# Weights of two projections read from the inputs by both token groups, no scratch copy, two sum banks per tile

## The chip, the cores and the metric

The kernel runs on one core of one Trainium2 chip. The metric is the device time of one execution in microseconds (us). The kernel before was timed three times: 4434.47, 4440.15 and 4441.75 us, median 4440.15 us.

## The reference, cut to what matters

One layer of a hybrid decoder for 560 tokens: 32 sample tokens, 16 learned meta tokens and 512 prompt tokens, each of width 2048, all in float32. The layer has five parts:

```
p   = rmsnorm(h) @ w_in            # 2048 x 8216
o   = gated delta rule heads (8) and forgetting attention heads (8) of p
h   = h + concat(o_gdn, o_fox) @ w_out          # w_out is 2048 x 2048
q   = rmsnorm(h) @ peer_w_query                 # 2048 x 2048: 8 heads x 2 halves x 128 columns
h   = h + PEER: per head top-16 of 128 x 128 product keys, then for each token and head
          16 rows of peer_u (dot with the token, gelu) and 16 rows of peer_v (weighted sum)
```

The last part reads 128 x 2 rows of 2048 floats for each token from two tables in device memory. Every row is 8 KB.

## The kernel before, in words

The tokens are split into two groups. FIRST (tag `a`) has 256 tokens in two tiles of 128; LATER (tag `b`) has 304 tokens in tiles of 128, 128 and 48. `front` (L243) runs the same five phases for each group, one after the other: `norm`, `heads`, `out` (`mix_out`, L2000), `ffn`, `route` (L2180). A phase ends with a barrier of all engines. After LATER's route comes `rest_of_experts`, which only works off expert rows.

The expert rows are a stream of 1088 items (`Stream`, L1692). An item is one indirect DMA, issued by POOL at L1869, that gathers 128 table rows of 8 KB (1 MB) into one of the six slots of a ring (RING = 6), and one VectorE instruction that uses it: L1947 for a row of `peer_u`, L1962 for a row of `peer_v`. POOL issues item i only when VectorE has used item i - 6. The stream starts after FIRST's route and runs beside all of LATER's phases. How many items VectorE takes in each phase is a written quota (`OVERLAP`): 48 in LATER's `out`, 8 in `ffn`, 36 in `route`. A `Share` (L1966) spreads the quota evenly: in `out` there are 24 steps, so VectorE takes two items before each add of a tile, and then waits for that tile's matmuls.

`mix_out` multiplies the mixed heads with `w_out` in 8 column blocks of GW = 256. Block 0 is already in the tile `lead`, loaded at the end of `heads`. Blocks 1 to 7 come from SP's queue (L2028) into the two halves of `w`, each load 2 MB. The load of block c is issued when the matmuls of block c - 2 are done. FIRST reads a block from the input, where a row of the block is a run of 1 KB, and ScalarE's queue writes it on to `w_out_scratch` (L2064, L2067). LATER reads the scratch, where one partition's share of a block is one run of 16 KB. TensorE (L2055) does 16 products of depth 128 per tile and block, two matmul instructions for each; its sums go to one PSUM bank per tile, and VectorE adds them to `hres` (L2082). TensorE may write a tile's bank again when the add of the block before is done. After block 2's load SP also loads the gain (1 MB) and the first two query weight blocks of 128 columns (1 MB each, `Lead.load`, L189).

`route` projects with the query weights, 16 blocks of 128 columns in four 1 MB slots, two in `lead` and two in `w` (L2235, matmul L2258). FIRST reads them from the input in runs of 512 B and ScalarE's queue writes them to `w_q_scratch` (L2296); LATER reads the scratch in runs of 8 KB. For each head VectorE then finds the top 16 and takes a part of its items.

All transfers use the same 16 DMA engines. The queue names of the profile are q0 for what POOL issues, q1 for SP and q10 for ScalarE.

Of the kernel before, what the change touches and what calls it, by code (L numbers as in the profile page):

```python
# [22 lines left out]
ALU = mybir.AluOpType  # L23
# [169 lines left out]
def build(nc, ins, outs):  # L193
    with ExitStack() as ctx:
# [5 lines left out]
        def cst(name, a=0, b=None):  # L200
# [9 lines left out]
            "w_out": nc.dram_tensor("w_out_scratch", (8, P, KT, 256), F32, kind="Internal").ap(),  # L210
            "w_q": nc.dram_tensor("w_q_scratch", (2 * HEADS, P, KT, P), F32, kind="Internal").ap(),
# [379 lines left out]
def heads(nc, ins, outs, mem, scr, group, stream, quota):  # L591
# [150 lines left out]
    with ctx:  # L742
# [3 lines left out]
        def _(sp):  # L746

            def weights():
# [11 lines left out]
                for s in range(2):  # L760
                    if samples:
                        sp.wait_ge(sem[f"w_packed{s}"], 16 * ((SEGMENTS - 1 - s) // W + 1))
                    half = slice(s * KT // 2, (s + 1) * KT // 2)
                    lead.load(sp, s, lead.rows[:, s, :].rearrange("p (k c) -> p k c", c=GW),
                              ins["w_out"][0].rearrange("(k p) c -> p k c", p=P)[:, half, 0:GW] if samples
                              else scr["w_out"][0][:, half, :])
# [1233 lines left out]
def mix_out(nc, ins, mem, scr, group, stream, quota):  # L2000
# [4 lines left out]
        nc, mem["gathering"], f"out_{group.tag}", "w_in0 w_in1 w_packed0 w_packed1 lead_packed x_in group_done group_added gain_in",  # L2005
        {"w": ([P, 2, KT, GW],)}, {"acc": [P, group.n, 512]},
# [5 lines left out]
    with ctx:  # L2012
# [7 lines left out]
        def _(sp):  # L2020
            for i, (rows, source) in parts:
                sp.dma_start(hres[rows, i, :], source).then_inc(sem["x_in"], 16)
            for c in range(1, STEPS):
                if c >= 3:
                    sp.wait_ge(sem["group_done"], (c - 1) * group.n)
                    if group.samples:
                        sp.wait_ge(sem[f"w_packed{c % 2}"], 16 * ((c - 1) // 2))
                sp.dma_start(w[:, c % 2], w_out[:, :, c * GW:(c + 1) * GW] if group.samples else scr["w_out"][c]  # L2028
                             ).then_inc(sem[f"w_in{c % 2}"], 16)
                if c == 2:  # L2030
                    sp.dma_start(mem["gain"][:], ins["norm_ffn"][0].partition_broadcast(P)).then_inc(sem["gain_in"], 16)
                    sp.wait_ge(sem["group_done"], group.n)
                    if group.samples:
                        sp.wait_ge(sem["lead_packed"], 16)
                    for s in range(2):
                        lead.load(sp, s, lead.tile[:, s], w_q[:, :, s * P:(s + 1) * P] if group.samples else scr["w_q"][s])
            if group.samples:
                sp.wait_ge(sem["w_packed0"], 16 * ((STEPS - 1) // 2))
                sp.wait_ge(sem["w_packed1"], 16 * (STEPS // 2))
# [3 lines left out]
        def _(pe):  # L2043
            for c in range(STEPS):
# [30 lines left out]
        def _(dve):  # L2075
            dve.wait_ge(sem["x_in"], 16 * len(parts))
            for c in range(STEPS):
                for i, r in enumerate(group.rows):
# [3 lines left out]
                    last = nc.vector.tensor_tensor(hres[0:r, i, at], hres[0:r, i, at], acc[0:r, i, 0:GW], ALU.add)  # L2082
# [97 lines left out]
def route(nc, ins, mem, scr, group, stream, quota):  # L2180
# [12 lines left out]
        "w_in0 w_in1 w_in2 w_in3 w_packed0 w_packed1 w_packed2 w_packed3 projected0 projected1 query_copied0 query_copied1 scored0 scored1 scores_copied0 scores_copied1 "  # L2193
        "scores_read cleared dve_passed dve_order tabled marked picked indexed pool_order best_found negated exped",
        {"w": ([P, 2, KT, P],), "q": ([P, 2, N],), "q_fold": ([P, 2, P],), "sc": ([P, T, 2, KEYS],), "top": ([P, T, 2, TOPK],),
# [25 lines left out]
    def slot(j):  # L2221

        return lead.tile[:, j % 4] if j % 4 < 2 else B.w[:, j % 4 - 2]

    with ctx:
# [3 lines left out]
        def _(sp):  # L2229
            for j in range(2, 2 * HEADS):  # L2230
                if j >= 4:
                    sp.wait_ge(sem[f"projected{j % 2}"], j // 2 - 1)
                    if group.samples:
# [3 lines left out]
            if group.samples:  # L2237
                for s in range(2):
                    sp.wait_ge(sem[f"projected{s}"], HEADS - 1)
                    sp.wait_ge(sem[f"w_packed{s}"], 16 * HEADS // 2)  # L2240
                    for rows, source in token_parts(ins, LATER, s):
                        lead.load(sp, s, lead.rows[rows, s, :], source)
                for s in range(2, 4):
                    sp.wait_ge(sem[f"w_packed{s}"], 16 * HEADS // 2)

        @block.tensor
        def _(pe):
            for h in range(HEADS):
                for s in range(2):
                    j = 2 * h + s  # L2250
                    if j < 2:
                        pe.wait_ge(lead.landed[s], ready[s])
                    else:
                        pe.wait_ge(sem[f"w_in{j % 4}"], 16 * (j // 4 + (j % 4 >= 2)))
                    if h >= 1:
                        pe.wait_ge(sem[f"query_copied{s}"], h)
                    for k in range(KT):
                        last = nc.tensor.matmul(pq[s][:, 0:N], slot(j)[:, k, :], xiT[:, k, :],  # L2258
# [13 lines left out]
        def _(act):  # L2272
# [7 lines left out]
            for h in range(HEADS):  # L2280
                T = len(tiles_of(h))
                share.gelu(act, h * PARTS)
                for s in range(2):
# [10 lines left out]
                    if group.samples:  # L2294
                        j = 2 * h + s
# [196 lines left out]
```

## Time and profile before

| What | us |
|---|---|
| median of three executions | 4440.15 |
| span of the profiled execution | 4437.4 |
| VectorE busy | 3281.7 |
| TensorE matmul busy | 2369.9 |
| POOL busy | 2373.6 |
| ScalarE busy | 587.6 |

The profiled execution's time is its span plus what lies around it; the page gives no other time for it, and the span is 2.75 us under the median. The DMA engines moved 1513.70 MB in it. "Granted clock" is the share of full speed that TensorE was given in a stretch: 1.00 is the level of 2.4 GHz, 0.50 that of 1.2 GHz. The "DMA share" of a stretch is the mean busy share of the 16 engines; it can read a few hundredths above 1. In the instruction views a line with x16 is a run of 16 instructions, and the brackets tell how long the engine was idle before it and what released it.

### The profile page before, as it was taken

What the parts mean: (1) busy time and instruction counts of PE and PEld (TensorE: products, weight loads), DVE (VectorE), ACT (ScalarE), POOL (GpSimd) and SP (SyncE); (2) the same over time, 40 slices, a digit from 0 to 9 for tenths busy, and PEclk for the clock granted to TensorE, in tenths of its full rate; (3) what the DMA queues carried; (4) which work ended last, traced back from release to release, by engine and by line L of the source; (5) the groups of instructions that cost most, each with busy time, mean ns of one, the idle gap of its engine ahead of it and who ended that gap; (6) DMA issues with size and microseconds to landing.
All of it is one profiled execution on the core that took longest, in us unless ns stands there. A gap on an engine that the chain in (4) does not pass through costs nothing. (4 is left out here: it accounts for less than half of the span.)

```text
span 4437.4 us, 35313 instructions
## 1 busy us (share of the span) xinstructions
PE 2369.9 (53%) x11697; PEld 1879.6 (42%) x11697; DVE 3281.7 (74%) x4293; ACT 587.6 (13%) x1463; POOL 2373.6 (53%) x1345
## 2 busy tenths in 40 slices
PE   6999999988589999989749774100000000000000
PEld 5888888777466666666537553000000000000000
DVE  2333333305789999989876888999998899999998
ACT  2222222301112222222210011000000000000000
POOL 1001001001445555555465544888887888888886
PEclk8999999999789999999959887555555555555555
DMA  6766666487789999999999964999999999999998
GB/s 174 223 206 208 195 195 200 138 307 236 267 341 407 406 412 413 409 379 401 368 371 411 398 248 170 397 422 422 420 422 389 413 422 422 421 417 419 407 418 352
DMA packets 444573, 1513.70 MB, mean 341 GB/s; under 512 B 42684, under 2 KB 276848, under 8 KB 278488
## 3 DMA queue, kind: packets, MB, share of 16 engines
q0 software_dynamic: 161840, 1158.85, 64.4%
q1 hardware_dynamic: 269880, 251.94, 17.7%
q10 hardware_dynamic: 12672, 100.67, 5.7%
q8 instruction: 93, 1.52, 0.1%
q14 instruction: 88, 0.72, 0.0%
HBM read 1384.96 MB, written 126.21 MB: 341 GB/s over the span
## 5 line engine op out<-in xcount | busy, mean ns | idle before, releaser
L1962 DVE SCALAR_TENSOR_TENSOR ex_y<-ex_ring,ex_wt,ex_y 128x2048 f32<-128x2048 f32 x538 | 1272.2, 2365 | 102.2 <-DMA ex_ring<-in_peer_v_dram,idx_all 47.3
L1947 DVE CUSTOM_DVE_ANT_0 ex_ring<-ex_ring,ex_xi 128x2048 f32<-128x2048 f32 x544 | 1244.3, 2290 | 125.0 <-DMA ex_ring<-in_peer_u_dram,ex_idx_s 49.9
L1869 POOL DMA_INDIRECT ex_ring<-in_peer_u_dram,idx_all x384 | 791.2, 2060 | 310.8 <-DVE ex_hid L1947 207.0
L1869 POOL DMA_INDIRECT ex_ring<-in_peer_v_dram,idx_all x384 | 762.8, 1986 | 240.5 <-issue 118.3
L1901 PE MATMUL ex_fold<-ex_y,const 128*32 128x512 f32 (+1 forms) x48 | 24.9, 682 | 1113.2 <-DVE ex_y L1962 1113.2
L870 PE MATMUL heads_b_pj<-xnT_b,lead 128*128 128x304 f32 x2048 | 601.3, 431 | 15.2 <-DVE mixT_b L1539 9.4
L1901 PEld LDWEIGHTS ex_fold<-ex_y,const 128*32 128x32 f32 (+1 forms) x48 | 6.3, 137 | 1131.3 <-DVE ex_y L1962 1114.5
L1869 POOL DMA_INDIRECT ex_ring<-in_peer_u_dram,ex_idx_s x160 | 317.8, 1986 | 206.9 <-DVE ex_hid L1947 154.7
L870 PEld LDWEIGHTS heads_b_pj<-xnT_b,lead 128*128 128x128 f32 x2048 | 373.9, 195 | 126.5 <-issue 15.2
L1869 POOL DMA_INDIRECT ex_ring<-in_peer_v_dram,ex_idx_s x160 | 289.3, 1808 | 199.6 <-DVE ex_y L1962 133.1
L870 PE MATMUL heads_a_pj<-xnT_a,heads_a_w 128*128 128x256 f32 x1216 | 316.2, 398 | 1.8 <-DMA heads_a_w<-in_w_in_dram 1.8
L870 PEld LDWEIGHTS heads_a_pj<-xnT_a,heads_a_w 128*128 128x128 f32 x1216 | 226.9, 199 | 32.3 <-issue 2.9
L1919 ACT ACTIVATE ex_act<-ex_hid 128x16 f32<-128x16 f32 x34 | 7.3, 216 | 1686.6 <-DVE ex_hid L1947 1686.6
L870 PE MATMUL heads_a_pj<-xnT_a,lead 128*128 128x256 f32 x832 | 214.3, 397 | 3.6 <-PEq L283 3.6
L870 PEld LDWEIGHTS heads_a_pj<-xnT_a,lead 128*128 128x128 f32 x832 | 155.8, 199 | 24.6 <-issue 5.9
L2418 POOL TENSOR_TENSOR route_a_hot<-route_a_hot,route_a_table 128x544 f32<-128x544 f32 (+1 forms) x16 | 19.3, 1230 | 243.0 <-DVE route_a_hot L2396 243.0
L2055 PE MATMUL out_b_acc<-out_b_w,mixT_b 128*128 128x256 f32 (+1 forms) x672 | 147.5, 380 | 2.4 <-DVE hres_b L2082 1.5
L2055 PEld LDWEIGHTS out_b_acc<-out_b_w,mixT_b 128*128 128x128 f32 (+1 forms) x672 | 111.5, 168 | 38.3 <-issue 4.4
L1682 POOL DMA_DIRECT2D out_k_prompt_dram<-heads_a_f_kN x16 | 8.9, 559 | 220.8 <-ACT heads_a_f_kN L1304 220.8
L1664 POOL TENSOR_TENSOR heads_a_ub<-heads_a_uN,const 128x1024 f32<-128x1024 f32 x8 | 15.5, 1939 | 193.0 <-ACT heads_a_uN L1261 193.0
L1670 POOL DMA_DIRECT2D out_gdn_sample_dram<-heads_a_sout x8 | 7.7, 963 | 181.2 <-DVE heads_a_sout L1530 181.2
L2055 PE MATMUL out_a_acc<-out_a_w,mixT_a 128*128 128x256 f32 x448 | 100.5, 387 | 7.2 <-DMA out_a_w<-in_w_out_dram 7.1
(590 smaller groups left out, 4036.9 us busy)
## 6 DMA issues: line engine op xcount, KB each, us to landing
lead<-w_scratch SPq DMA_DIRECT2D x64, 1024.0 KB
heads_a_w<-in_w_in_dram SPq DMA_DIRECT2D x38, 1024.0 KB, 6.2
w_scratch<-heads_a_w ACTq DMA_DIRECT2D x38, 1024.0 KB, 4.2
lead<-in_w_in_dram SPq DMA_DIRECT2D x26, 1024.0 KB, 5.7
w_scratch<-lead ACTq DMA_DIRECT2D x26, 1024.0 KB, 4.1
out_a_w<-in_w_out_dram SPq DMA_DIRECT2D x7, 2048.0 KB, 14.4
w_out_scratch<-out_a_w ACTq DMA_DIRECT2D x7, 2048.0 KB, 9.4
out_b_w<-w_out_scratch SPq DMA_DIRECT2D x7, 2048.0 KB, 12.8
```

Source lines behind the costliest of these rows:

```text
L870: last = nc.tensor.matmul(pj[j % PJ][:, 0:N], slot(j)[:, k, :], xnT[:, k, :], start=(k == 0), stop=(k == KT - 1))
L1664: nc.gpsimd.tensor_tensor(B.ub[:], B.uN[:, 0, :].unsqueeze(1).to_broadcast([P, NB, HD]), cst("members", 0, NB).unsqueeze(2).to_broadcast([ ...
L1670: pool.dma_start(outs["gdn_sample"][0, :, h].rearrange("b k v -> k b v"), B.sout[:]).then_inc(sem["gs_out"], 16)
L1682: pool.dma_start(out[place, h, :], rows[own_rows, t, :]).then_inc(sem[f"{own}_out{t}"], 16)
L1869: pool.indirect_dma_start(self.ring[:, i % RING, :], None, self.tables[which], bass.IndirectOffsetOnAxis(ap=self.index(s, g, k), axis=0)). ...
L1901: last = self.nc.tensor.matmul(self.fold[0:rows, c:c + BANK], self.mem["cst"]("ident", r * rows, (r + 1) * rows), self.sum_of(s)[:, c:c + ...
L1919: self.nc.scalar.activation(self.act[:, g % 2, :], self.hid[:, g % 2, :], ACT.Gelu).then_inc(self.sem["activated"], 1)
L1947: nc.vector.tensor_tensor_reduce(ring, ring, self.tokens(s)[:], 1.0, 0.0, ALU.mult, ALU.add, self.hid[:, g % 2, k:k + 1]).then_inc(self.se ...
L1962: nc.vector.scalar_tensor_tensor(y, ring, wt, y, ALU.mult, ALU.add).then_inc(self.sem["consumed"], 1)
L2055: last = nc.tensor.matmul(acc[0:b - a, i, 0:GW], mixT[:, k, a:b], weights[:, k, :], start=(k == 0), stop=(k == KT - 1))
L2418: order.mark(nc.gpsimd.tensor_tensor(hot[s][:, :, :, 0:n], hot[s][:, :, :, 0:n], B.table[:, s, 0:T, 0:n].unsqueeze(2).to_broadcast([P, T, ...
```

## The change

Both scratch tensors go, with every write to them and every wait for such a write. LATER reads `w_out` and `peer_w_query` from the inputs, as FIRST does. Query weights are loaded 256 columns at a time, one whole head: 2 MB in runs of 1 KB, into three slots (`lead` and the two of a `w` twice as large). The load of head h waits for the projection of head h - 3. In `mix_out` each tile has two PSUM banks, so TensorE waits for the add of two blocks before instead of one. The load of LATER's tokens into `lead` at the end of FIRST's route waits for head 6's projection, as it did before.

```diff
@@ heads, end
-                              ins["w_out"][0]....[:, half, 0:GW] if samples
-                              else scr["w_out"][0][:, half, :])
+                              ins["w_out"][0].rearrange("(k p) c -> p k c", p=P)[:, half, 0:GW])
@@ mix_out
-        {"w": ([P, 2, KT, GW],)}, {"acc": [P, group.n, 512]},
+        {"w": ([P, 2, KT, GW],)}, {"acc": [P, 2 * group.n, 512]},
...
                 if c >= 3:
                     sp.wait_ge(sem["group_done"], (c - 1) * group.n)
-                    if group.samples:
-                        sp.wait_ge(sem[f"w_packed{c % 2}"], 16 * ((c - 1) // 2))
-                sp.dma_start(w[:, c % 2], w_out[:, :, c * GW:(c + 1) * GW] if group.samples else scr["w_out"][c]
-                             ).then_inc(sem[f"w_in{c % 2}"], 16)
+                sp.dma_start(w[:, c % 2], w_out[:, :, c * GW:(c + 1) * GW]).then_inc(sem[f"w_in{c % 2}"], 16)
                 if c == 2:
...
                     for s in range(2):
-                        lead.load(sp, s, lead.tile[:, s], w_q[:, :, s * P:(s + 1) * P] if group.samples else scr["w_q"][s])
+                        half = slice(s * KT // 2, (s + 1) * KT // 2)
+                        lead.load(sp, s, first[:, half, :], w_q[:, half, 0:GW])
...
-                    if c >= 1:
-                        pe.wait_ge(sem["group_added"], (c - 1) * group.n + i + 1)
+                    if c >= 2:
+                        pe.wait_ge(sem["group_added"], (c - 2) * group.n + i + 1)
                     for k in range(KT):
-                        last = nc.tensor.matmul(acc[0:b - a, i, 0:GW], mixT[:, k, a:b], weights[:, k, :],
+                        last = nc.tensor.matmul(acc[0:b - a, c % 2 * group.n + i, 0:GW], mixT[:, k, a:b], weights[:, k, :],
...
-            if group.samples:
-                act.wait_ge(lead.landed[0], ready[0])
-                act.wait_ge(lead.landed[1], ready[1])
-                act.dma_start(scr["w_out"][0], first).then_inc(sem["lead_packed"], 16)
-            for c in range(1, STEPS if group.samples else 0):
-                act.wait_ge(sem[f"w_in{c % 2}"], 16 * ((c + 1) // 2))
-                act.dma_start(scr["w_out"][c], w[:, c % 2]).then_inc(sem[f"w_packed{c % 2}"], 16)
@@ route
-    def slot(j):
-        return lead.tile[:, j % 4] if j % 4 < 2 else B.w[:, j % 4 - 2]
+    first = lead.rows.rearrange("p s (k c) -> p (s k) c", c=GW)
+    def slot(h):
+        return B.w[:, h % 3 - 1] if h % 3 else first
...
-            for j in range(2, 2 * HEADS):
-                if j >= 4:
-                    sp.wait_ge(sem[f"projected{j % 2}"], j // 2 - 1)
-                    if group.samples:
-                        sp.wait_ge(sem[f"w_packed{j % 4}"], 16 * (j // 4))
-                sp.dma_start(slot(j), w_q[:, :, j * P:(j + 1) * P] if group.samples else scr["w_q"][j]
-                             ).then_inc(sem[f"w_in{j % 4}"], 16)
+            for h in range(1, HEADS):
+                if h >= 3:
+                    sp.wait_ge(sem["projected1"], h - 2)
+                sp.dma_start(slot(h), w_q[:, :, h * GW:(h + 1) * GW]).then_inc(sem[f"w_in{h % 3}"], 16)
...
-                    if group.samples:
-                        j = 2 * h + s
-                        act.dma_start(scr["w_q"][j], slot(j)).then_inc(sem[f"w_packed{j % 4}"], 16)
```

## Rows read from the trace of the kernel before

**Rows 1.** Windows by stage: us, busy and count per engine, PEclk, DMA share, GB/s
```profile
893.00:1022.00 129.00, 115.91 (x512) 99.77 (x512) 8.68 (x18) 4.36 (x6) 0.00 (x0) 0.95 0.84 293
1035.00:1160.00 125.00, 121.69 (x576) 106.28 (x576) 85.62 (x459) 23.95 (x111) 38.97 (x53) 0.98 0.84 270
2310.00:2480.00 170.00, 167.08 (x750) 127.27 (x751) 110.92 (x94) 1.72 (x3) 85.67 (x50) 0.98 1.01 411
2526.00:2760.00 234.00, 156.73 (x592) 117.22 (x592) 196.94 (x649) 31.61 (x155) 101.28 (x97) 0.83 0.65 237
```
**Rows 2.** Timeline of TensorE in FIRST's out: start, us, work, [idle before]
```profile
893.28 15.45 PE L2055 MATMUL out_a_acc<-lead,mixT_a 128*128 128x256 f32 x64 [3.75 <-PEq L283]
914.52 58.55 PE L2055 MATMUL out_a_acc<-out_a_w,mixT_a 128*128 128x256 f32 x256 [5.79 <-DMA out_a_w<-in_w_out_dram]
```
**Rows 3.** Waits from 880 to 1040: us in total, times, longest
```profile
PE out_a_acc L2055 <- DMA out_a_w<-in_w_out_dram: 7.1, 3, 5.8
```
**Rows 4.** Timeline of VectorE in FIRST's out: a tile's add
```profile
938.24 0.42 DVE L2082 TENSOR_TENSOR hres_a<-hres_a,out_a_acc 128x256 f32<-128x256 f32 x1 [6.49 <-PE out_a_acc L2055]
```
**Rows 5.** Window of FIRST's first tile after the wait
```profile
914.50:924.40 9.90, 9.88 (x33) 8.24 (x34) 0.00 (x0) 0.00 (x0) 0.00 (x0) 0.72 1.06 408
```
**Rows 6.** DMA queues from 896 to 900: packets, MB, engine share
```profile
q10 hardware_dynamic: 84, 1.38, 89.4%
q1 hardware_dynamic: 36, 0.16, 10.5%
```
**Rows 7.** DMA queues from 908 to 912, input weights alone
```profile
q1 hardware_dynamic: 1364, 1.39, 108.8%
```
**Rows 8.** DMA issues of LATER's out: KB each, median us to landing
```profile
out_b_w<-w_out_scratch SPq DMA_DIRECT2D x7, 2048.0 KB, 12.8
```
**Rows 9.** Timeline of TensorE in LATER's out
```profile
2310.56 23.81 PE L2055 MATMUL out_b_acc<-lead,mixT_b 128*128 128x256 f32 x96 [10.54 <-PEq L742]
2335.24 35.13 PE L2055 MATMUL out_b_acc<-out_b_w,mixT_b 128*128 128x256 f32 x160 [0.88 <-DMA out_b_w<-w_out_scratch]
2371.86 112.35 PE L2055 MATMUL out_b_acc<-out_b_w,mixT_b 128*48 128x256 f32 x512 [1.49 <-DVE hres_b L2082]
```
**Rows 10.** Timeline of VectorE in LATER's out: first and last add
```profile
2328.44 0.42 DVE L2082 TENSOR_TENSOR hres_b<-hres_b,out_b_acc 128x256 f32<-128x256 f32 x1 [19.53 <-DMA hres_b<-in_x_prompt_dram]
2484.24 0.41 DVE L2082 TENSOR_TENSOR hres_b<-hres_b,out_b_acc 48x256 f32<-48x256 f32 x1 [2.14 <-PE out_b_acc L2055]
```
**Rows 11.** Waits from 2300 to 2480
```profile
DVE ex_ring L1947 <- DMA ex_ring<-in_peer_u_dram,ex_idx_s: 23.9, 7, 10.9
```
**Rows 12.** Timeline of POOL in LATER's out
```profile
2331.88 2.27 POOL L1869 DMA_INDIRECT ex_ring<-in_peer_u_dram,ex_idx_s  x1 [19.68 <-DVE ex_hid L1947]
2347.47 2.04 POOL L1865 DMA_DIRECT2D ex_xi<-xi_scratch  x4 [10.79 <-DVE ex_hid L1947]
```
**Rows 13.** DMA queues from 2371 to 2375, the gather alone
```profile
q0 software_dynamic: 237, 1.70, 101.8%
```
**Rows 14.** DMA queues from 1186 to 1189, 32-byte runs beside the gather
```profile
q0 software_dynamic: 172, 1.20, 97.0%
q1 hardware_dynamic: 172, 0.01, 3.5%
```
**Rows 15.** DMA queues from 2212 to 2212.5, 512-byte runs beside the gather
```profile
q0 software_dynamic: 22, 0.17, 94.4%
q1 hardware_dynamic: 22, 0.01, 7.4%
```
**Rows 16.** DMA queues from 2383 to 2387, scratch weights beside the gather
```profile
q1 hardware_dynamic: 70, 1.15, 67.0%
q0 software_dynamic: 77, 0.57, 35.1%
```
**Rows 17.** Timelines of TensorE and VectorE in LATER's route
```profile
2546.36 16.54 PE L2258 MATMUL route_b_pq<-mixT_b,route_b_w 128*128 128x304 f32 x64
2571.39 1.25 DVE L2342 MAX8 route_b_top<-route_b_sc 128x8 f32<-128x128 f32 x6
```

More of the change, by code:

```diff
@@ L2004, in mix_out @@
     ctx, sem, buf = phase(
-        nc, mem["gathering"], f"out_{group.tag}", "w_in0 w_in1 w_packed0 w_packed1 lead_packed x_in group_done group_added gain_in",
-        {"w": ([P, 2, KT, GW],)}, {"acc": [P, group.n, 512]},
+        nc, mem["gathering"], f"out_{group.tag}", "w_in0 w_in1 x_in group_done group_added gain_in",
+        {"w": ([P, 2, KT, GW],)}, {"acc": [P, 2 * group.n, 512]},
     )
@@ L2081, in _ @@
                     at = slice(c * GW, (c + 1) * GW)
-                    last = nc.vector.tensor_tensor(hres[0:r, i, at], hres[0:r, i, at], acc[0:r, i, 0:GW], ALU.add)
+                    last = nc.vector.tensor_tensor(hres[0:r, i, at], hres[0:r, i, at], acc[0:r, c % 2 * group.n + i, 0:GW], ALU.add)
                     last.then_inc(sem["group_added"], 1)
@@ L2229, in _ @@
         def _(sp):
-            for j in range(2, 2 * HEADS):
-                if j >= 4:
-                    sp.wait_ge(sem[f"projected{j % 2}"], j // 2 - 1)
-                    if group.samples:
-                        sp.wait_ge(sem[f"w_packed{j % 4}"], 16 * (j // 4))
-                sp.dma_start(slot(j), w_q[:, :, j * P:(j + 1) * P] if group.samples else scr["w_q"][j]
-                             ).then_inc(sem[f"w_in{j % 4}"], 16)
-            if group.samples:
+            for h in range(1, HEADS):
+                if h >= 3:
+                    sp.wait_ge(sem["projected1"], h - 2)
+                sp.dma_start(slot(h), w_q[:, :, h * GW:(h + 1) * GW]).then_inc(sem[f"w_in{h % 3}"], 16)
+            if group is FIRST:
+                sp.wait_ge(sem["projected1"], (HEADS - 1) // 3 * 3 + 1)
                 for s in range(2):
-                    sp.wait_ge(sem[f"projected{s}"], HEADS - 1)
-                    sp.wait_ge(sem[f"w_packed{s}"], 16 * HEADS // 2)
                     for rows, source in token_parts(ins, LATER, s):
                         lead.load(sp, s, lead.rows[rows, s, :], source)
-                for s in range(2, 4):
-                    sp.wait_ge(sem[f"w_packed{s}"], 16 * HEADS // 2)
         @block.tensor
@@ L2249, in _ @@
                 for s in range(2):
-                    j = 2 * h + s
[L2251 to L2254, printed above, removed]
+                    if h == 0 and s == 0:
+                        pe.wait_ge(lead.landed[0], ready[0])
+                        pe.wait_ge(lead.landed[1], ready[1])
+                    elif s == 0:
+                        pe.wait_ge(sem[f"w_in{h % 3}"], 16 * (h // 3 + (h % 3 > 0)))
                     if h >= 1:
@@ L2257, in _ @@
                     for k in range(KT):
-                        last = nc.tensor.matmul(pq[s][:, 0:N], slot(j)[:, k, :], xiT[:, k, :],
+                        last = nc.tensor.matmul(pq[s][:, 0:N], slot(h)[:, k, s * P:(s + 1) * P], xiT[:, k, :],
                                                 start=(k == 0), stop=(k == KT - 1))
@@ L2293, in _ @@
                     last.then_inc(sem[f"query_copied{s}"], 1)
-                    if group.samples:
-                        j = 2 * h + s
-                        act.dma_start(scr["w_q"][j], slot(j)).then_inc(sem[f"w_packed{j % 4}"], 16)
                 for s in range(2):
```

10 lines of the change are left out of this document (2 added, 8 removed).

## The prediction

> **What bounds the kernel now.** I read the stage windows first [rows 1]. The change touches four stages, and they have different limits. In FIRST's `out` TensorE works 115.9 of 129 us at a DMA share of 0.84. In FIRST's `route` it works 121.7 of 125 us, so every query load is hidden there. In LATER's `out` two things are full at once: TensorE (167 of 170 us) and the DMA engines (share 1.01, 411 GB/s), because the expert gather runs beside it. LATER's `route` is VectorE's (196.9 of 234 us) at a DMA share of 0.65. Quotas fix how many items each stage works off, so a stage that gets longer or shorter moves everything behind it by the same time.
>
> Next I read TensorE's timeline where it waits for weights. In FIRST's `out` it stands 5.79 us before block 1 [rows 2], 7.1 us in three waits in all [rows 3]. In LATER's it never stands longer than 1.49 us once started [rows 9], and a 2 MB load lands 12.8 us after its issue [rows 8] against a block's 3 x 7.02 = 21.1 us (112.35 us for 16 tiles, 32 records each).
>
> Last come the queue counts, which decide this case. When both queues have work, they serve the same number of packets, whatever the sizes. With 32-byte runs on q1 the count is 172 to 172, while q0 keeps moving 1.20 MB [rows 14]. With 512-byte runs it is 22 to 22 [rows 15]. With the scratch weights' 16 KB runs it is 70 to 77, and q1 takes 67% of the engines' time [rows 16]. So today a scratch load overtakes the gather (16 KB against 8 KB per turn). A load in 1 KB runs will get 1 KB per turn.
>
> **Prices.** One 2 MB load in 1 KB runs is 2048 packets. Alone it goes at 1364 / 4 = 341 packets per us [rows 7], so 6.0 us. A scratch load alone, at the gather's 1.70 MB in 4 us [rows 13], is 2.10 / 0.425 = 4.9 us. A gather item is 1.05 / 0.425 = 2.47 us, and the six of a block are 14.8 us. While the gather has a backlog, each packet of the load waits for one of the gather's: 4 / 237 us + 1 / 341 us = 0.0198 us per pair, 2048 x 0.0198 = 40.6 us per load.
>
> **FIRST's out.** The scratch writes go. They held the engines just when block 1 was wanted: 896 to 900, q10 has 89.4% and q1 10.5% [rows 6]. Without them the activations (2.1 MB, 4.9 us) and block 1 (6.0 us) are through about 11 us plus the start of the transfers after 893.3, and block 0's products end at 908.7 (893.28 + 15.45 [rows 2]). I leave 0.5 us of the 7.1 us wait [rows 3]. The long wait also costs clock: the tile behind it takes 9.90 us at a granted clock of 0.72 [rows 5], where a tile takes 6.49 + 0.42 = 6.91 us [rows 4], 3.0 us more. Sum: -(6.6 + 3.0) = -9.6 us; between -6 (a third of it stays) and -10.1. The second bank is worth nothing here, as the add (0.42 us) lies beside the other tile's products.
>
> **FIRST's route.** TensorE never waited for weights, and 2 MB in 6.0 us is far below a head (125 / 8 = 15.6 us). ScalarE's 16 scratch writes leave its path between two copies: -0.5 us, between -1 and 0.
>
> **LATER's heads, end.** Block 0 (2 MB) is read in 1 KB runs from about 2212 on. Even at 40.6 us it has landed long before 2310.56 [rows 9]. It costs 1.1 us more DMA time, but the gather gets more turns: 0, between -1 and +2.
>
> **LATER's out.** I follow the DMA engines' work from 2328.44, when the activations have landed [rows 10]. The ring is full then, as POOL's next issue (2331.88) still waited for VectorE [rows 12]. From there on the gather wins most of the time, so VectorE gets its items early, uses its quota (two per tile) and POOL fills the ring. Only then do the weights get whole engines. A weight block that TensorE waits for therefore lands when the gather has nothing left to do. For block 3 that is: q1 has served blocks 1, 2, 3 and the query head (4 x 6.0) and the gain (1 MB, 2.5), 26.5 us; q0 has served the 18 items of tiles 0 to 8 plus six in the ring minus the six there at the start, 18 x 2.47 = 44.5 us, and one load of tokens [rows 12], 2.5 us. Together 73.5 us. By turns alone q1 would have served only 73.5 / 0.0198 = 3700 of its 8300 packets, so the gather must indeed run dry. This gives 2401.9; the engines reached 411 and not 425 GB/s in this stage [rows 1], 2.5 us more, so 2404.4. Before, block 3 began at 2371.86 + 7.02 = 2378.9 [rows 9] (the group of 512 records begins with block 2's last tile). That is +25.5 us, and the tile behind such a wait pays up to 3.0 us of clock: +28 us. The later blocks need 6.0 + 14.8 = 20.8 us of DMA each against 21.1 us of TensorE: no further loss and nothing given back. The 15 us of ring filling in this sum is a loss because the next stages did not lack items.
>
> Bounds: if only DMA time is added, 8 x 1.1 = 8.8 us less the 2.14 us that VectorE waited for TensorE at the last tile [rows 10], +7. If each of blocks 4 to 7 stops TensorE again and pays the clock, 28 + 4 x 3 = +40. I take 28, as the counts are equal in three rows. The second bank takes away the 1.49 us wait for VectorE [rows 9], but TensorE then waits for its weights anyway: 0 on this path. VectorE's waits for `peer_u` rows (23.9 us [rows 11]) shrink, and it waits for TensorE instead.
>
> The Trainium skill ("DMA: Bandwidth & Descriptors", section "Queues, rings and completion order") says that an engine alternates between queue rows by whole packets, and that a packet typically holds 9 to 17 descriptors. If a 1 KB run were such a descriptor, a turn would carry 9 to 17 KB and weights would land as today. Rows 14 and 15 show single short runs alternating one to one with the gather's, which speaks against it.
>
> **LATER's route.** Head 1 (2 MB) is issued at about 2526 and was wanted at 2546.36 [rows 17]. Meanwhile VectorE takes seven items ahead; with those already under way some nine are gathered, 9 x 2.47 = 22 us. In 20 us by turns the load gets 1000 of 2048 packets; then a last 5 us of turns (250) and 800 alone (2.3 us): it lands about 2555, TensorE is 9 us late, plus 1 to 3 of clock. VectorE began head 1 only at 2571.39, and TensorE had projected at 2562.9 and scored some 1.5 us later [rows 17], so 7 us are cover. +4 us, between 0 and +10. Later heads have 26 us each (the stage's 234 over 8, less its tail) for 6.0 us of weights and four items: nothing.
>
> **Sum.** -9.6 - 0.5 + 0 + 28 + 4 = +21.9 us. The span 4437.4 becomes 4459.3, and with the 2.75 us by which the median lies above the span the time is 4462 us.
>
> **Rivals.**
> (a) *Turns by bytes or by bundles.* The loads keep their share and only DMA time is added: -9.6 - 0.5 + 7 + 0 = -3, 4437 us. For it: DMA share 1.01 leaves only work to count. Against it: rows 14 to 16. The skill's rule above would end here. 11%.
> (b) *Everything in LATER is hidden*, and the second bank saves 1.5 us: -9.6 - 0.5 - 1.5 = -11.6, 4429 us, faster. It needs loads that land within 21.1 us of issue. Today they take 12.8 [rows 8], but with an 8 KB packet between any two of theirs it fails unless the gather pauses. 8%.
> (c) *TensorE starves at every block*, because the gather keeps a backlog all the time: (40.6 - 21.1) x 6 = +117, 4547 us. The quota speaks against it: VectorE stops two items behind TensorE's tiles, and POOL six further. 4%.
>
> **How the numbers follow.** Forecast 77%, own range 4448 to 4478 from the bounds above (out +16 to +40). The overall range takes in (a): 4436 to 4484. Differences below 0.2% (8.9 us) cannot be told from none here. Slower: most of the forecast and (c), 0.78. Same: (a) and the forecast's edge, 0.14. Faster: (b), 0.08.
>
> **What would show it.** In FIRST's `out` the wait before block 1 is gone and q10 moves nothing. In LATER's `out` TensorE stands before block 2 (about 8 us) and longest before block 3 (about 20 us) for `in_w_out_dram`, VectorE waits for TensorE rather than for the gather, and the median landing goes from 12.8 to over 20 us, with equal packet counts of q0 and q1. In LATER's `route` TensorE stands before head 1. If the landings stay near 13 us, the turn rule is wrong and with it the sign.

## The result, and the profile after

The kernel after takes 4468.53 us in the median of four executions (4463.92 to 4471.14), the kernel before 4437.31 us beside it (4432.54 to 4441.75). The ratio is 1.0068, 95% interval [1.0054, 1.0083]: slower by 24 to 37 us. The forecast was 4462 us, +22 on the profiled span. The profiled execution of after has a span of 4462.1 us, 24.7 more than before. The median lies 6.4 us above that span, because the profiled execution of after was the fastest of its four; the four of before have their median 0.1 us below their profiled span. In the runs below this distance goes from -0.5 to +6.8. So a stage's time from one profile is good to a few us, and what a version costs is read from the ratio.

The four stages after, in the columns of [rows 1] (stretch, its length, busy us and count of TensorE's matmuls, its weight loads, VectorE, ScalarE and POOL, then granted clock, DMA share, GB/s):

```profile
890.00:1011.00 121.00, 113.47 (x512) 98.88 (x512) 8.73 (x18) 4.33 (x6) 0.00 (x0) 0.97 0.54 173
1023.60:1148.00 124.40, 120.01 (x576) 105.10 (x576) 86.67 (x465) 23.95 (x111) 40.23 (x55) 1.00 0.41 136
2297.90:2501.00 203.10, 172.73 (x768) 130.30 (x768) 113.13 (x95) 1.51 (x3) 80.52 (x51) 0.92 0.93 354
2542.80:2787.00 244.20, 156.19 (x592) 116.51 (x592) 199.40 (x650) 31.62 (x155) 105.72 (x97) 0.81 0.64 228
```

FIRST's two stages became lighter and a little shorter: the DMA share fell from 0.84 to 0.54 and 0.41. LATER's `out` went from 173.7 to 203.1 us, from TensorE's first product to the start of the last add. TensorE is busy there for almost as long as before (172.7 us for all 768 matmuls; the window of [rows 1] has 167.1 us for 750 of them), and the DMA engines are *less* busy than before (0.93 against 1.01). The stage is therefore longer because TensorE stood, and at that moment the engines were moving something else.

TensorE's timeline (start, us, work, idle before it and its releaser) says where. These lines answer to [rows 2, 9, 17]:

```profile
891.19 16.51 PE L2045 MATMUL out_a_acc<-lead,mixT_a 128*128 128x256 f32 x64 [3.23 <-PEq L281]
908.46 96.96 PE L2045 MATMUL out_a_acc<-out_a_w,mixT_a 128*128 128x256 f32 x448 [0.76 <-DMA out_a_w<-in_w_out_dram]
...
2297.89 23.35 PE L2045 MATMUL out_b_acc<-lead,mixT_b 128*128 128x256 f32 x96 [13.12 <-PEq L740]
2321.97 42.17 PE L2045 MATMUL out_b_acc<-out_b_w,mixT_b 128*128 128x256 f32 x192 [0.73 <-DMA out_b_w<-in_w_out_dram]
2391.01 64.98 PE L2045 MATMUL out_b_acc<-out_b_w,mixT_b 128*128 128x256 f32 x288 [26.88 <-DMA out_b_w<-in_w_out_dram]
2457.43 21.12 PE L2045 MATMUL out_b_acc<-out_b_w,mixT_b 128*128 128x256 f32 x96 [1.43 <-DMA out_b_w<-in_w_out_dram]
...
2574.92 18.62 PE L2237 MATMUL route_b_pq<-mixT_b,route_b_w 128*128 128x304 f32 x64 [11.57 <-DMA route_b_w<-in_peer_w_query_dram]
```

In FIRST's `out` the wait of 5.79 us before block 1 is 0.76, and blocks 1 to 7 run as one piece of 96.96 us. In LATER's, blocks 1 and 2 start without delay (0.73 us, then none). Before block 3 TensorE stands 26.88 us. After it the waits are 1.43 and 1.24 us. In LATER's `route` it stands 11.57 us before head 1.

SP issued block 3's load at 2343.12, and it landed at 2391.0, 47.9 us later. The median landing of a block is 23.7 us where it was 12.8 [rows 8]. The queue counts say what happened meanwhile. These are the two queues of after in three stretches one behind the other (packets, MB, share of the engines): 2316 to 2328, 2340 to 2388, 2388 to 2392.

```profile
q1 hardware_dynamic: 3598, 3.67, 85.9%
q0 software_dynamic: 142, 1.07, 21.2%
...
q0 software_dynamic: 2353, 17.03, 87.1%
q1 hardware_dynamic: 2347, 2.39, 14.7%
...
q1 hardware_dynamic: 1305, 1.32, 92.9%
q0 software_dynamic: 40, 0.20, 11.9%
```

For 48 us each queue was served 2350 packets, to within six. The gather moved 17.03 MB with its turns and the weights 2.39 MB. As soon as the gather had run out, the weights moved at 326 packets per us and the block was there 3 us later. Both limits count here. From 2340 to the landing q1 was served 3274 packets, the 2048 of block 3 and before them a rest of the query head. Turns brought 2347 of them; by turns alone, at 49 per us, the last of them would have come some 16 us later (an estimate). So in this run the end of the gather set the landing. The gather ran out because VectorE had used the items that its quota allows up to block 3's first tile, and stood waiting for that tile. By then POOL had filled the ring. Its timeline has the last issue at 2376.98, and the next one only after 25.5 us of idleness:

```profile
2376.98 0.94 POOL L1866 DMA_INDIRECT ex_ring<-in_peer_v_dram,ex_idx_s  x1 [0.30 <-issue]
2403.43 2.27 POOL L1866 DMA_INDIRECT ex_ring<-in_peer_u_dram,ex_idx_s  x1 [25.51 <-DVE ex_hid L1944]
```

VectorE's timeline after: it waits for the activations until 2316.00, then 24.13 us for TensorE's tile of block 3, and the last add ends the stage at 2500.94 (2484.24 before [rows 10]); in `route` it waits 7.91 us for head 1's scores:

```profile
2316.00 0.42 DVE L2065 TENSOR_TENSOR hres_b<-hres_b,out_b_acc 128x256 f32<-128x256 f32 x1 [19.74 <-DMA hres_b<-in_x_prompt_dram]
2399.99 0.42 DVE L2065 TENSOR_TENSOR hres_b<-hres_b,out_b_acc 128x256 f32<-128x256 f32 x1 [24.13 <-PE out_b_acc L2045]
2500.94 0.41 DVE L2065 TENSOR_TENSOR hres_b<-hres_b,out_b_acc 48x256 f32<-48x256 f32 x1 [2.14 <-PE out_b_acc L2045]
2595.79 1.25 DVE L2318 MAX8 route_b_top<-route_b_sc 128x8 f32<-128x128 f32 x6 [7.91 <-ACT route_b_sc L2278]
```

Its waits from 2290 to 2505 (us in total, times, longest) show the exchange: those for gathered rows fell from 23.9 us [rows 11] to 12.0, those for TensorE are now 57.1.

```profile
DVE hres_b L2065 <- PE out_b_acc L2045: 57.1, 16, 24.1
DVE ex_ring L1944 <- DMA ex_ring<-in_peer_u_dram,ex_idx_s: 12.0, 5, 9.9
```

### The profile page after: what moved, and what is told of

Its sections match the earlier page's. It is cut to its first block and busy times, and to the rows that moved or that the text cites. A ratio compares the mean times of both kernels' runs of the same rounds, so it can differ in the third digit from the quotient of the medians.

```text
span 4462.1 us, 35238 instructions
## 1 busy us (share of the span) xinstructions
PE 2362.6 (53%) x11697; PEld 1871.1 (42%) x11697; DVE 3281.6 (74%) x4293; ACT 587.7 (13%) x1463; POOL 2375.7 (53%) x1345
## 5 line engine op out<-in xcount | busy, mean ns | idle before, releaser
L2045 PEld LDWEIGHTS out_b_acc<-out_b_w,mixT_b 128*128 128x128 f32 (+1 forms) x672 | 112.8, 170 | 66.9 <-DMA out_b_w<-in_w_out_dram 32.2
## 6 DMA issues: line engine op xcount, KB each, us to landing
out_b_w<-in_w_out_dram SPq DMA_DIRECT2D x7, 2048.0 KB, 23.7
```

Of the source, the lines that this page charges most:

```text
L2045: last = nc.tensor.matmul(acc[0:b - a, c % 2 * group.n + i, 0:GW], mixT[:, k, a:b], weights[:, k, :], start=(k == 0), stop=(k == KT - 1))
```

## The experiments

The theory: LATER's loads lose because two busy queues get equal numbers of packets, and a packet is one run of the load. So the price is set by the length of a run. The rivals: the same bytes simply cost more DMA time in short runs; the order in SP's queue (gain and query head ahead of block 3) makes block 3 late; the second bank; LATER's `route`. Each run is given against the kernel before, timed beside it. "Out" is LATER's `out` from TensorE's first product to the start of the last add: 173.7 us before, 203.1 us after.

**Long runs in LATER's out.** The same bytes and the same bank and wait code, in 16 KB runs. The blocks hold other elements of the matrix, so LATER's outputs are not the reference's; what the gather fetches beside this stage was chosen by FIRST and is the same:

```diff
-                sp.dma_start(w[:, c % 2], w_out[:, :, c * GW:(c + 1) * GW])...
+                flat = ins["w_out"][0].rearrange("(p a) c -> p (a c)", p=P)          # LATER only
+                sp.dma_start(w[:, c % 2].rearrange("p k c -> p (k c)"), flat[:, c * 4096:(c + 1) * 4096])...
```

> The changed kernel, but LATER's blocks 1 to 7 of w_out and the query head loaded in the out stage come from the inputs in runs of 16 KB per partition instead of 1 KB (same bytes, same queue, same waits; the blocks hold other elements of the matrices, so LATER's values from there on are others). Theory of turns: a load is 128 packets instead of 2048, lands about 12 us after its issue, the 26.9 us wait before block 3 goes, the out stage (2297.9 to 2501) is about 28 us shorter, and the kernel is about 29 us faster than the changed one, near 4438 less 0 to 4. Theory of added DMA time alone: 8 loads x 1.1 us = 9 us faster, 4459. If the cause were the two banks or the new slots: no change, 4468.

Measured: 4434.32 us, ratio 0.9998 [0.9988, 1.0009]; out took 171.8 us. TensorE's timeline in this kernel:

```profile
2320.05 147.41 PE L2057 MATMUL out_b_acc<-out_b_w,mixT_b 128*128 128x256 f32 x672 [0.30 <-DMA out_b_w<-in_w_out_dram]
2541.52 19.54 PE L2249 MATMUL route_b_pq<-mixT_b,route_b_w 128*128 128x304 f32 x64 [12.36 <-DMA route_b_w<-in_peer_w_query_dram]
```

All seven blocks are one piece behind a wait of 0.30 us, and loads land in 12.9 us in the median again. The length of the runs costs the whole 31 us of out, and of the kernel 31 us by the two ratios or 34 by the two medians. Had it been only DMA time, 9 us would have come back. The second line shows that the wait in `route` is there without the one in out: it has its own cause.

**One bank.** After, with TensorE waiting for the add of the block before, as it did:

```diff
-        {"w": ([P, 2, KT, GW],)}, {"acc": [P, 2 * group.n, 512]},
+        {"w": ([P, 2, KT, GW],)}, {"acc": [P, group.n, 512]},
-                    if c >= 2:
-                        pe.wait_ge(sem["group_added"], (c - 2) * group.n + i + 1)
+                    if c >= 1:
+                        pe.wait_ge(sem["group_added"], (c - 1) * group.n + i + 1)
```

> The changed kernel with one sum bank per tile in both out stages again (TensorE waits for the add of the block before). Theory of turns: TensorE's waits in LATER are for weights and VectorE is ahead of it from block 3 on, so 0, at most +2 us, 4468 to 4470. Theory that the second bank lets TensorE and the gather collide: a few us faster. Theory that the bank gains something in the change: up to 7 us slower.

Measured: 4470.42 us, ratio 1.0082 [1.0066, 1.0099], which overlaps after's interval; out 204.4 us, with 26.8 us before block 3. Here the second bank is worth nothing that can be told.

**The second bank alone**, the same edit the other way round in the kernel before:

```diff
-        {"w": ([P, 2, KT, GW],)}, {"acc": [P, group.n, 512]},
+        {"w": ([P, 2, KT, GW],)}, {"acc": [P, 2 * group.n, 512]},
```

> The kernel before with only the two sum banks per tile. TensorE's one wait of 1.49 us for VectorE's add goes; VectorE then has the DMA engines' pace as its limit. 0 to 1.5 us faster than before, no difference that can be measured. If the banks had let TensorE run ahead to a gain: up to 3 us, the 3.4 us of TensorE's waits for adds and weights together.

Measured: 4439.27 us against 4440.3, ratio 0.9992 [0.9983, 1.0002]. The 1.49 us wait for VectorE [rows 9] is gone, and TensorE waits 2.06 us for weights in its place. So with both versions around it the bank does nothing.

**Long runs in LATER's route**, `w_out` left as in after:

```diff
-                sp.dma_start(slot(h), w_q[:, :, h * GW:(h + 1) * GW])...
+                long = ...                                                            # slot(h), flat, LATER only
+                sp.dma_start(long, ins["peer_w_query"][0].rearrange("(p a) c -> p (a c)", p=P)[:, h * 4096:(h + 1) * 4096])...
```

> The changed kernel, but LATER's route loads heads 1 to 7 of the query weights in runs of 16 KB per partition (same bytes, queue and waits; the heads hold other elements of the matrix, so LATER's choice of experts is another). Theory of turns: the 11.6 us wait of TensorE before head 1 goes and VectorE starts head 1 some 7.9 us earlier, so 7 to 8 us faster than the changed kernel, 4461. Theory that the route stage only got a larger slot scheme: no change, 4468. The out stage stays as it is (26.9 us before block 3).

Measured: 4466.45 us, ratio 1.0067 [1.0049, 1.0085]. The expectation missed. TensorE has no wait before head 1, yet the stage gained only 2 us from its start to the first spread write (251.2 us; after 253.2, before 245.2). TensorE's and VectorE's timelines of this kernel:

```profile
2547.69 18.26 PE L2242 MATMUL route_b_pq<-mixT_b,lead 128*128 128x304 f32 x64 [6.74 <-PEq L283]
2567.07 16.54 PE L2242 MATMUL route_b_pq<-mixT_b,route_b_w 128*128 128x304 f32 x64
...
2567.57 2.35 DVE L1959 SCALAR_TENSOR_TENSOR ex_y<-ex_ring,ex_wt,ex_y 128x2048 f32<-128x2048 f32 x1 [5.86 <-DMA ex_ring<-in_peer_v_dram,ex_idx_s]
2572.88 0.87 DVE L2323 MAX8 route_b_top<-route_b_sc 128x8 f32<-128x128 f32 x4
```

VectorE now waits 2.06 and then 5.86 us for gathered rows, and starts head 0's MAX8 25.2 us into the stage where after has 21.2. So the wait has moved from TensorE to VectorE: the long loads take from the gather what the short ones had left it. Both versions issue heads 1 and 2 whole at the start of the stage, 4 MB, where the kernel before issued 2 MB. (The scores are other ones here, so other experts are gathered, and later heads are not compared.)

**Long runs in both:**

```diff
+ the edits of "Long runs in LATER's out" and "Long runs in LATER's route" together
```

> The changed kernel with every 2 MB load of LATER from the inputs in runs of 16 KB per partition: w_out blocks 1 to 7, the query head and heads 1 to 7 (other elements of the matrices, so LATER's values and experts are others). Theory: what is left is what the change gains in FIRST, 10 to 13 us: 5 to 8 us faster than with long runs in the out stage alone, 4426 to 4430.

Measured: 4434.87 us, ratio 0.9986 [0.9976, 0.9996]. Against long runs in out alone this is no faster by the medians and 5 us faster by the ratios, whose intervals overlap; so the 5 to 8 us that were expected are neither shown nor excluded. VectorE's timeline shows the same two waits as above, and head 0's MAX8 comes at 2539.22, 24.9 us after the stage's first product at 2514.28:

```profile
2526.48 2.29 DVE L1944 CUSTOM_DVE_ANT_0 ex_ring<-ex_ring,ex_xi 128x2048 f32<-128x2048 f32 x1 [2.51 <-DMA ex_ring<-in_peer_u_dram,ex_idx_s]
2534.52 2.35 DVE L1959 SCALAR_TENSOR_TENSOR ex_y<-ex_ring,ex_wt,ex_y 128x2048 f32<-128x2048 f32 x1 [5.74 <-DMA ex_ring<-in_peer_v_dram,ex_idx_s]
```

Even with all long runs and no scratch the kernel is only 0.1% faster than before, though FIRST is shorter.

**Runs of 2 KB in LATER's out**, half way between in turns:

```diff
+                    flat = ins["w_out"][0].rearrange("(p a) c -> p a c", p=P)          # LATER only
+                    sp.dma_start(w[:, c % 2]..., flat[:, c % 2 * 8:c % 2 * 8 + 8, c // 2 * 512:c // 2 * 512 + 512])...
```

> The changed kernel, but LATER's blocks 1 to 7 of w_out are loaded in runs of 2 KB (8 per partition; other elements of the matrix, so LATER's values are others); the query head stays at 1 KB. Theory of turns: about 2000 of the 3085 packets that queue q1 served between 2336 and 2388 belong to block 3 and become 1000, each turn pair 16.9 + 5.2 ns: block 3 lands after 20.5 us (rest of the query head) + 22.6 us = 43 us instead of 52 us, so the wait before block 3 falls from 27 to 17 us. The ring still fills, but a part of that moves to the blocks behind, so the out stage gets 5 to 12 us shorter and the kernel 4456 to 4463. Theory of added DMA time alone: 7 x 0.7 = 5 us and no change in where TensorE waits.

Measured: 4456.27 us, ratio 1.0051 [1.0031, 1.0071]; out 198.8 us, 19.06 us before block 3 (17 expected) and 3.21 before a later one. The queue counts from 2352 to 2380 are equal again, with 2 KB per turn:

```profile
q0 software_dynamic: 1259, 9.21, 78.4%
q1 hardware_dynamic: 1263, 2.52, 23.3%
```

Twice the bytes per turn took 29% off the wait.

**Two queues.** Half of each block of LATER's out (and of the query head) is issued by ScalarE, so that short runs get two turns in three:

```diff
+                    sp.dma_start(w[:, c % 2, 0:KT // 2], w_out[:, 0:KT // 2, c * GW:(c + 1) * GW])...
...
+            for c in range(1, STEPS if not group.samples else 0):
...
+                act.dma_start(w[:, c % 2, KT // 2:KT], w_out[:, KT // 2:KT, c * GW:(c + 1) * GW])...
```

> The changed kernel, but in LATER's out stage the second half of each w_out block and of the query head is issued from ScalarE's queue, so that two queues of short runs stand against the gather. Theory of turns: a round is one gather packet and two of 1 KB, 16.9 + 5.8 = 22.7 ns, so a 2 MB load beside the gather takes 1024 x 22.7 ns = 23 us instead of 40.6. q1 has 1540 packets instead of 3085 to serve between 2336 and block 3, 35 us: block 3 lands about 2371 and the wait before it falls from 27 to 7 us. Later blocks wait a few us each while the ring fills. Out stage 10 to 18 us shorter, kernel 4450 to 4458. Theory of added DMA time or of bytes: the same bytes in the same runs, no change, 4468.

Measured: 4455.69 us, ratio 1.0038 [1.0024, 1.0053]; out 194.0 us. The wait before block 3 is 13.50 us, half of after's (7 were expected), and one of 3.46 follows. The counts from 2352 to 2382, while the gather had a backlog, are equal for three queues:

```profile
q0 software_dynamic: 1341, 9.74, 77.1%
q10 hardware_dynamic: 1342, 1.36, 12.8%
q1 hardware_dynamic: 1343, 1.35, 12.7%
```

Nothing about the runs or the bytes was changed, only the number of queues that hold them, and the weights got two turns of three. Block 3 landed here before the gather ran dry. This is the plainest sign that the engines count turns.

**Gain and query head last.** They go behind block 7 in SP's queue, so that nothing but `w_out` stands ahead of block 3:

```diff
-                if c == 2:
+                if c == STEPS - 1:
                     sp.dma_start(mem["gain"][:], ...)
```

> The changed kernel, but the gain and the query head are loaded behind the last w_out block in both out stages instead of behind block 2. Theory of turns with the ledger of DMA work: 8.5 us of work leave the stretch before the blocks that TensorE waits for. No wait before block 3, one of about 19 us before block 4 instead of 27 before block 3. Out stage 7 to 8 us shorter, kernel about 4461. If only single load latencies mattered and not the order in the queue: no change.

Measured: 4465.33 us, ratio 1.0064 [1.0048, 1.0081]; out 199.3 us. The wait before block 3 was to vanish and is still 22.16 us:

```profile
2388.38 65.80 PE L2045 MATMUL out_b_acc<-out_b_w,mixT_b 128*128 128x256 f32 x288 [22.16 <-DMA out_b_w<-in_w_out_dram]
```

With 3 MB less ahead of it, block 3 comes 4.7 us earlier relative to TensorE, where 8.5 us of DMA work had left the stretch. Its load was issued at 2345.20 and landed 43.1 us later, though nothing else was ahead of it in SP's queue. The first fence has the queue counts from 2352 to 2384. The second has the window 2328 to 2348 of this run and the window at the same distance from the stage's start in after:

```profile
q0 software_dynamic: 1601, 11.68, 87.2%
q1 hardware_dynamic: 1600, 1.64, 14.7%
```

```profile
2328.00:2348.00 20.00, 20.00 (x92) 15.00 (x92) 12.51 (x12) 0.22 (x1) 8.08 (x11) 1.00 0.86 305
2326.60:2346.60 20.00, 20.00 (x93) 15.00 (x92) 9.35 (x10) 0.22 (x1) 7.78 (x10) 1.00 1.04 366
```

Two things kept the gain small. Block 3's load is issued only when block 1's products are done, and until then the engines were partly idle: a DMA share of 0.86 instead of 1.04, some 3.6 us of work in 20 us, which leaves about 4.9 of the 8.5 us. And by turns alone its 2048 packets need 41.8 us at 49 per us, so it could not have come much earlier.

**Wide blocks.** Blocks of 512 columns and half the depth, so runs of 2 KB with the reference's elements, 2 MB each as before; the query head last. VectorE adds after every second block. Both groups do so:

```diff
-                sp.dma_start(w[:, c % 2], w_out[:, :, c * GW:(c + 1) * GW])...
+                sp.dma_start(w[:, j % 2], w_out[:, j % 2 * HK:(j % 2 + 1) * HK, j // 2 * BW:(j // 2 + 1) * BW])...
```

> The changed kernel with w_out in column blocks of 512, half of the depth per 2 MB load (runs of 2 KB, correct order of the matrix), both groups, and the gain and the query head loaded last. Sums in PSUM over two loads; VectorE adds 4 times 3 tiles of 512 columns and takes four items before each. Theory of turns: a load beside the gather takes 1024 x 22.1 ns = 22.6 us against 21.1 us of TensorE, so each load is at most 1 to 3 us late, and the 27 us wait goes. LATER's out stage 18 to 26 us shorter, kernel 4443 to 4450. Added DMA time alone: 8 x 0.7 = 5 us, 4463.

Measured: 4454.17 us, ratio 1.0033 [1.0021, 1.0044]; out 189.2 us, its longest wait 6.15 us. That is 13.9 us off out (18 to 26 were expected), and some 6 of it are lost in `ffn`. VectorE's share is cut into 12 steps here, so four items instead of two stand between the last add and the first normalised tile, which starts 14.5 us after the last add instead of 9.7; this accounts for 4.8 us of the 6.

**Wide blocks, and route's first heads over two queues:**

```diff
+            for h in range(1, 1 if group.samples else 3):
+                act.dma_start(slot(h)[:, KT // 2:KT], w_q[:, KT // 2:KT, h * GW:(h + 1) * GW])...
```

> The kernel with wide blocks, and in LATER's route the second halves of heads 1 and 2 issued from ScalarE's queue. Theory of turns: head 1 takes 23 us beside the gather instead of over 30, TensorE's wait before it falls from 11.6 to 2 or 3 us, and VectorE starts head 1 some 6 to 8 us earlier: 6 to 8 us faster than with wide blocks alone, 4436 to 4443. By added DMA time alone: equal to wide blocks alone.

Measured: 4444.64 us, ratio 1.0020 [1.0010, 1.0029], 0.2% over before. TensorE's wait before head 1 fell from 13.30 to 8.13 us (2 to 3 were expected), and VectorE's MAX8 of head 1 came 47.9 us into the stage where after has 53.0.

**Blocks of 1024 columns**, a quarter of the depth, runs of 4 KB, the share cut into 24 steps again, with the same edit in `route`, for both groups:

```diff
-                sp.dma_start(w[:, c % 2], w_out[:, :, c * GW:(c + 1) * GW])...
+                sp.dma_start(w[:, j % 2], w_out[:, j % 4 * HK:(j % 4 + 1) * HK, j // 4 * BW:(j // 4 + 1) * BW])...
...
+                    share.take(dve, (4 * c + 3) * group.n + i)
```

> w_out in column blocks of 1024, a quarter of the depth per 2 MB load (runs of 4 KB, the matrix in its right order), both groups; sums over four loads in two banks per tile; VectorE takes 18 of its items before the first add and adds 1024 columns at once; gain and query head last; route with heads 1 and 2 from two queues. Theory of turns: a load is 512 packets, 16.9 + 9.9 ns per pair, 13.7 us beside the gather against 21.1 us of TensorE, so TensorE never waits for weights and LATER's out stage takes 170 to 174 us (184.4 with 2 KB runs, 173.7 before): 10 to 14 us faster than wide blocks with the route edit, 4431 to 4435, below the kernel before by 4 to 8. If the ring's filling and not the run length made the losses of the out stage: VectorE runs ahead of the adds here and fills the ring even earlier, so still 4440 or more.

Measured: **4426.54 us** against 4440.3 beside it, ratio 0.9971 [0.9958, 0.9984]: faster than both kernels, by 14 us than before and, by the two ratios, about 43 than after. TensorE's timeline in out and the queue counts from 2350 to 2354:

```profile
2297.94 23.65 PE L2048 MATMUL out_b_acc<-lead,mixT_b 128*128 128x512 f32 x48 [8.22 <-PEq L740]
2321.52 146.57 PE L2048 MATMUL out_b_acc<-out_b_w,mixT_b 128*128 128x512 f32 x336
...
q0 software_dynamic: 146, 1.07, 63.1%
q1 hardware_dynamic: 151, 0.62, 37.8%
```

The turns are still one to one, 146 to 151. But a turn is now 4 KB, and q1 moves 0.62 MB while the gather moves 1.07: a load lands in 18.5 us in the median, less than the 21.1 us of a block, and TensorE never waits. So the scratch could go; what it had bought was the length of its runs. The profile also says where the 14 us come from: LATER's `out` starts at 2297.94 where it started at 2310.56 before, 12.6 us earlier, and the span ends 12.6 us earlier. All of the gain is FIRST's, and LATER's stages together give nothing of it back. Runs of 4 KB were tried only together with the query head last, the finer share and the edit in `route`, so what each of these is worth in this kernel is not shown.

Put together, out by the bytes that the weights get per turn of the gather: 1 KB 203.1 us, 2 KB 198.8 (by longer runs) and 194.0 (by two queues), 4 KB 170.2 to the last product's end and 171.4 with its add, 16 KB 171.8 and 173.1, and 173.7 in the kernel before. The wide blocks of 2 KB took 189.2 and, in the version with the edit in `route`, 184.4 us. Their query head is last, so the order is worth more once the runs are longer: at 1 KB it brought 3.8 us. From 4 KB on there is nothing more to win, as a load then lands within a block's time.

## Why the prediction was right, and where it was not

*Sign and cause.* Right: LATER's `out` is slower by one long wait for weights, for the reason that the counts of [rows 14 to 16] gave. Predicted 0.0198 us per pair of packets, 50.5 per us; measured 2350 pairs in 48 us, 49 per us. Rival (a), only DMA time, is excluded by the first experiment (31 to 34 us came back, not 9) and by the two queues. Rival (b) and rival (c) did not occur: the landing rose above 21.1 us, and the gather did run dry.

*FIRST's out.* Predicted -9.6 us, measured 114.3 us against 123.1 from start to last add, -8.8. The wait that I had put at 0.5 us is 0.76, and no tile behind it is slow: the granted clock of the stretch is 0.97 against 0.95. About 1 us of the gain was lost on block 0, whose products took 16.51 us instead of 15.45. A further -2.1 us lies ahead of the stage (891.19 against 893.28) where nothing had been changed; other versions with this same code began between 890.9 and 892.8, and the kernel before with only the second bank at 891.80, so I take it as scatter.

*FIRST's route.* Predicted -0.5; the start of the phase behind it moved a further 1.6 us than the start of `route`. One profile does not carry such a difference.

*LATER's heads.* Predicted 0; from norm's start to out's start the offset went from -13.1 to -12.7 us. Right.

*LATER's out.* Predicted +28, measured +29.4 (203.1 against 173.7). The size came out within 1.4 us. The ledger, the sum of all the DMA engines' work up to block 3, is the step that carried it: it put block 3's landing 93.8 us after the stage's first product (2404.4 - 2310.56), and it came after 93.1 (2391.0 - 2297.89), 3 us after the gather had run out. From 2316 to the landing q0 moved 19.92 MB, which is the 18 items and the load of tokens of the sum. But the working was off in four places, and that they left the total alone is in part luck.
- The waits were to be 8 us before block 2 and 20 before block 3. There was none before block 2 and 26.88 before block 3. I had let the gather have its backlog from the start of the stage. But VectorE stood until 2316.00 for the activations, used nothing of the ring, and POOL could issue nothing: the gather was dry. So from 2316 to 2328 q1 was served 3598 packets against 142, and block 2 came through undelayed.
- The ledger is not the whole rule. It takes the engines as always busy and lets a block land only when the gather has run out. With the query head last the engines had idle time, and 8.5 us less work brought 4.7 us. With 2 KB runs and with two queues block 3 landed while the gather still had a backlog, by its turns. What the runs fit is the sooner of two times: when turns have served the load and all that stands before it in its queue, and a few us after the gather has run out. In after it was the second.
- A load alone was priced at 6.0 us. From 2316 to 2320 q1 alone was served 1503 packets, 376 per us: 5.4 us.
- The slow tile was put at up to 3.0 us. The granted clock of the stage is 0.92 against 0.98, so the step is right, but it cost 1.6 us: the three blocks behind the wait took 64.98 us, where three of 21.12 us make 63.4.

That blocks 4 to 7 would give nothing back and lose nothing was nearly right (two waits, 2.7 us in all). The 29.4 us are then block 3's start, 24.8 us later from the stage's first product (93.1 against 68.3), the slow tile's 1.6 and these 2.7.

*The Trainium skill's rule* ("DMA: Bandwidth & Descriptors", section "Queues, rings and completion order") says that an engine alternates by whole packets, of 9 to 17 descriptors typically. Alternating by packets is what the counts show. If each 1 KB run is a descriptor, q1 would by the second half of the rule have had 9 KB and more per turn, by estimate enough for loads about as fast as before. The counts of after, 2347 packets with 2.39 MB, are one run of 1 KB per turn. The measurement decides.

*LATER's route.* Predicted +4, measured +7.9 to VectorE's MAX8 of head 1 (53.0 us into the stage against 45.2) and +8.0 to the first spread write. This is the mis-sized term, by half. TensorE's wait was 11.57 us and not 9, so head 1's projection began 32.2 us into the stage instead of 20.1. It took 18.62 us at a granted clock of 0.89, where it took 16.54 at 1.00 before. Of these 14.1 us only 6.2 were covered, where I had put 7. And I had counted only TensorE's side. The long-run versions show another one: 4 MB of query weights at the start of the stage instead of 2 MB seems to delay either head 1's weights (short runs) or the gathered rows that VectorE wants before head 0 (long runs), and the stage gains only 2 us by their exchange. How much of the 8 us is the run length and how much the larger load is not separated: a version with single 128-column blocks of long runs and no scratch was not tried.

*The sum.* +21.9 predicted, +24.7 measured on the span: by the starts of the stages, 21.9 + 0.8 (FIRST's out) - 2.1 (ahead of it) - 0.6 (FIRST's `ffn`) - 1.1 (FIRST's route) + 0.4 (heads) + 1.4 (LATER's out) - 0.2 (its `ffn`) + 4.0 (its route) = 24.5. The medians lie 31.2 us apart: 24.7 in the profiled spans, and 6.5 because the median is 6.4 us above the span after and 0.1 below it before. The forecast added the 2.75 us of the three executions that it knew.

## What to carry to other kernels

When a queue with large packets (an indirect gather of 8 KB rows) has a backlog, what another queue gets beside it is its run length per turn, not its share of the bytes. So before a repacked scratch is given up, work out landing = packets x (one turn of each queue), with the packets that stand before the load in its queue, against the time that the consumer leaves. If the gather stops first, for want of free slots, the load lands soon after that. If it doesn't fit, widen the block and cut its depth instead (the same bytes and buffer; with runs of 4 KB and the edits that went with them, faster than with the scratch), or spread the load over a second queue. And look at the start of a stage: a load of twice the size may cost time there even in long runs, for whoever wants the gather first (not tested by itself here).

## What the runs showed of the hardware

- Beside the backlogged gather the queues get equal numbers of packets: 2353 to 2347 in 48 us with runs of 1 KB, 1259 to 1263 in 28 us with 2 KB, 146 to 151 in 4 us with 4 KB, and 1341, 1342 and 1343 in 30 us for three queues.
- 1 KB runs alone went at 376 packets per us, 1.54 MB in 4 us (385 GB/s), against the 425 GB/s of the gather alone [rows 13]. The short run costs a tenth when nothing competes. Beside the gather a load of 1 KB runs with nothing before it in its queue took 43.1 us to land, where the median in 16 KB runs is 12.8.
- Splitting one load between SP's and ScalarE's queues halved a wait (26.88 to 13.50 us).
- After waits of 8 to 14 us in `route` head 1's projection took 18.06 to 19.60 us, where a head takes 16.54 after none. The wait is paid a second time, by 1.5 to 3 us.
